# Down product of the first feed-forward: one Strassen-Winograd product behind the last gate and up chunk, instead of slices between the chunks

**Profile.** The page is one execution under the profiler, slowest core; times in us unless marked ns, Lnnn a source line. Parts: engine busy times, 40 slices in busy tenths (PEclk is TensorE's granted clock), DMA queues, the critical chain, the costliest instruction groups (busy, mean ns, idle before and its releaser), DMA issues. The chain is left out here.

```text
span 1143.2 us, 15562 instructions; the slowest of 8 cores (1139.7 to 1143.2 us)
## 1 busy us (share of the span) xinstructions
PE 1109.5 (97%) x6128; PEld 958.3 (84%) x6128; DVE 654.3 (57%) x962; ACT 418.1 (37%) x746; POOL 244.2 (21%) x174
## 2 busy tenths in 40 slices
PE   6999999999999999999999999899999999999996
PEld 5788888888888888888888776798999888989996
DVE  6976666666666666666666489556646344342202
ACT  6953333333333333333333255445544332330001
POOL 0343222233222233222233000201232311000001
PEclk9999999999999999999999999999999999999998
DMA  9602222221221221122111352411310310999930
GB/s 271 174 28 56 56 56 56 52 51 56 56 56 56 56 56 55 47 56 51 48 47 50 73 158 71 118 54 47 99 45 27 109 45 3 299 323 336 302 114 19
DMA packets 48536, 106.53 MB, mean 93 GB/s; under 512 B 5712, under 2 KB 18512, under 8 KB 48336
## 3 DMA queue, kind: packets, MB, share of 16 engines
q1 hardware_dynamic: 48464, 105.54, 31.3%
HBM read 103.39 MB, written 2.13 MB: 92 GB/s over the span
## 5 line engine op out<-in xcount | busy, mean ns | idle before, releaser
L886 PE MATMUL ps<-operands_a,op_hi 128*128 128x512 f32 x352 | 137.9, 392 | 8.0 <-DVE operands_a L1899 8.0
L1870 DVE TENSOR_TENSOR op_lo<-op_sum,op_hi 128x512 fp32r<-128x512 f32 x118 | 91.3, 787 | 94.8 <-POOL op_sum L2492 92.5
L887 PE MATMUL ps<-operands_a,op_hi 128*128 128x512 f32 x352 | 137.5, 391 | 0.0
L888 PE MATMUL ps<-operands_a,op_lo 128*128 128x512 f32 x352 | 137.4, 390 | 0.0
L886 PE MATMUL ps<-hidden_r,wdh 128*128 128x512 f32 x320 | 124.6, 389 | 0.0
L887 PE MATMUL ps<-hidden_r,wdh 128*128 128x512 f32 x320 | 124.5, 389 | 0.0
L888 PE MATMUL ps<-hidden_r,wdl 128*128 128x512 f32 x320 | 124.5, 389 | 0.0
L2498 POOL TENSOR_TENSOR hidden<-hidden,rstd 128x512 f32<-128x512 f32 x44 | 68.1, 1550 | 250.8 <-ACT hidden L1490 250.8
L2017 DVE TENSOR_TENSOR y<-ps,y 128x1024 f32<-128x1024 f32 x72 | 87.7, 1218 | 53.8 <-PE ps L888 53.8
L1445 ACT ACTIVATE hidden<-ps 128x512 f32<-128x512 f32 x80 | 47.9, 599 | 161.1 <-PE ps L888 159.8
L886 PE MATMUL ps<-operands_b,op_hi 128*128 128x512 f32 x240 | 93.4, 389 | 0.0
(11 more groups left out here) (279 smaller groups left out, 2185.7 us busy)
## 6 DMA issues: line engine op xcount, KB each, us to landing
w<-wg SPq DMA_DIRECT2D x22, 512.0 KB, 11.0
w<-wu SPq DMA_DIRECT2D x22, 512.0 KB, 11.5
w<-wd SPq DMA_DIRECT2D x22, 512.0 KB, 5.2
wd_raw<-wd SPq DMA_DIRECT2D x80, 128.0 KB, 2.3
a_raw<-wg SPq DMA_DIRECT2D x22, 256.0 KB, 4.1
a_raw<-wu SPq DMA_DIRECT2D x22, 256.0 KB, 5.1
op_sum<-wg SPq DMA_DIRECT2D x20, 256.0 KB, 4.3
op_sum<-wu SPq DMA_DIRECT2D x20, 256.0 KB, 2.6
```

The costliest lines, as they stand in the source:

```text
L886: pe.matmul(out, wa, xa, start=start, stop=False, skip_group_check=True)
L887: pe.matmul(out, wa, xb, start=False, stop=False, skip_group_check=True)
L888: return pe.matmul(out, wb, xa, start=False, stop=stop, skip_group_check=True)
L1870: dve.tensor_tensor(op_lo[:, op_slot(op), :, :], op_fp32(c, op), op_hi[:, op_slot(op), :, :].bitcast(F32), ALU.subtract).then_inc(op_ready, 1)
```

**Old kernel.**

| | before |
|---|---|
| time, median of 3 runs | 1145.84 us (1144.52 to 1146.44) |
| span of the profiled execution, slowest core | 1143.2 us |
| spans of the eight cores | 1139.7 to 1143.2 us |
| mean granted TensorE clock of the eight cores | 0.994 to 0.997 |
| PE busy, share of the span | 1109.5 us, 97% |
| VectorE (DVE) busy | 654.3 us, 57% |
| ScalarE (ACT) busy | 418.1 us, 37% |
| GpSimd (POOL) busy | 244.2 us, 21% |

**Task.**

```python
def swiglu(x, w_gate, w_up, w_down):
    return (jax.nn.silu(x @ w_gate) * (x @ w_up)) @ w_down

def encoder_layer(x, past, ...):
    h = x + 0.5 * rms_norm(swiglu(rms_norm(x, ff1_pre_g), ff1_w_gate, ff1_w_up, ff1_w_down), ff1_post_g)
    mix, rows = token_mixer(rms_norm(h, mix_pre_g), past, w_in, ...)     # two kinds of attention
    h = h + rms_norm(mix, mix_post_g)
    h = h + 0.5 * rms_norm(swiglu(rms_norm(h, ff2_pre_g), ff2_w_gate, ...), ff2_post_g)
    return rms_norm(h, final_g), rows
```

**Change tried.**

- The seven gate and up products of a chunk now follow one another without down slices; odd and even chunks use different halves of the eight PSUM banks (`chunk_bank`).
- The hidden values and their four Strassen sums (VectorE, `t_adds`) and the four sums of the down weights (GpSimd, `down_sums`) are written to DRAM as they are made, pair by pair (`keep_hidden`, `keep_sums`).
- Behind the last chunk the down product runs as seven products of quarters (`STAGES`), each over 11 pairs of chunks. A step (one pair of one stage) loads one weight block and one hidden block of 256 KB each into rings of 8 and 6 places. ScalarE makes both high parts, VectorE the low part of the hidden block and, in the first stage, of the weight block; from the second stage on (`POOL_FROM`) GpSimd makes the weight's low part. A step is 12 matmuls of 512 columns.
- Between steps come the copies and adds of the finished quarters; tile 0 of `y` is complete before the last stage, and its root, residual and split run beside that stage (steps 66 to 75). The bridge behind the last step does tile 1.
- The sums of squares are added on VectorE or GpSimd first, so that ten matmuls by ones are left of sixteen.

```diff
-PROGRAM = ["A12", "A11", "A22", 0, "S1", "S2", 1, "S4", "S3", 2, 3]
+PROGRAM = ["A11", "A12", "S1", "S2", "A22", "S4", "S3"]
...
+KPAIRS = HIDDEN // 2
+STAGES = [("A11", "B11"), ("A12", "B21"), ("S2", "T2"), ("A22", "T4"), ("S3", "T3"), ("S1", "T1"), ("S4", "B22")]
+STAGE_BANK = [4, 0, 4, 0, 4, 0, 4]
+STEPS_1 = len(STAGES) * KPAIRS
+RING_A, RING_B = 8, 6
+POOL_FROM = KPAIRS
...
@@ sync @@
+            def keep_sums(pair):
...
+                sp.dma_start(kept_a[pair, :, :], flat(sums_s)).then_inc(s_kept, 16)
+            def keep_hidden(c):
...
+                    sp.dma_start(kept_b[pair, :, TT:3 * TT], flat(h_gates(c))).then_inc(b2_kept, 16)
...
+                    sp.dma_start(kept_b[pair, :, 3 * TT:7 * TT], flat(sums_t)).then_inc(t_kept, 16)
...
+            for n in range(RING_B, STEPS_1):
+                load_b(n)
+                if n + 2 < STEPS_1:
+                    load_a(n + 2)
...
@@ tensor @@
-            def down_slice(c, i):
...
+            def step(s, k):
+                n = KPAIRS * s + k
...
+                for d in range(KH):
+                    c = slice(d * P, (d + 1) * P)
+                    last = split3(pe, ps[:, STAGE_BANK[s] + d, :], a_hi[:, c], a_lo[:, c], b_hi, b_lo,
+                                  start=k == 0 and not ONTO[s], stop=k == KPAIRS - 1)
+                last.then_inc(step_done, 1)
...
-                for item in program(c):
-                    if item in OPS:
-                        product(c, item)
-                    else:
-                        down_slice(c, item)
-            last_out()
+                for op in program(c):
+                    product(c, op)
+            for s in range(len(STAGES)):
+                for k in range(KPAIRS):
+                    step(s, k)
+                    if (s, k) == (5, 4):
+                        out_square_sum()
+            first_second_sum()
             first_values(0)
...
@@ scalar @@
+                for n in range(RING_B, STEPS_1):
+                    b_hi(n)
+                    if n + 2 < STEPS_1:
+                        a_hi(n + 2)
...
+                    elif n == 66:
+                        act.wait_ge(out_sums, 1)
+                        tile_root(2, ps[:, 4, :], 0)
+                    elif 67 <= n < 67 + KC:
+                        high(0, n - 67)
+                    elif n == 75:
+                        for k in range(KH, KC):
+                            square(1, k)
...
@@ vector @@
+            def t_adds(pair):
...
+                dve.tensor_tensor(sums_t[:, 2, :], b22, b12, ALU.subtract).then_inc(t_made, 1)
...
+                for n in range(RING_B, STEPS_1):
+                    b_lo(n)
+                    if n + 2 < POOL_FROM:
+                        a_lo(n + 2)
...
+                    elif n == 72:
+                        for d in range(KH):
+                            add_y(5, d, KH, 1, 3 * KH)
+                        for d in range(KH):
+                            add_y(5, d, 0, 1, KH)
+                    if 67 <= n < 67 + KC:
+                        resid_made(0, n - 67)
+                    if 68 <= n < 68 + KC:
+                        low(0, n - 68)
...
@@ gpsimd @@
+            def a_lo(n):
+                raw_a, lo, hi = a_places(n)
+                pool.wait_ge(a_high, n + 1)
+                pool.tensor_tensor(lo, raw_a, hi.bitcast(F32), ALU.subtract).then_inc(a_low_p, 1)
...
+            for n in range(POOL_FROM, STEPS_1 + 2):
+                if n < STEPS_1:
+                    a_lo(n)
+                if 67 < n - 2 - 1 < 67 + KC:
+                    second_add(n - 2 - 1 - 67)
```

More of the change, by code:

```diff
@@ L263 @@
 DOWN_BANKS = [0, 1, 4, 5, 6, 7, 2, 3]
[L266 to L306, removed]
+UNITS_2 = [(0, 1), (2, 3), (4, 5), (6,), (7,)]
+SUMS_AFTER = {3: [0], 5: [1], 7: [2, 3, 4]}
 def build_program(nc):
@@ L844, in _ @@
             sp.wait_ge(sq_ready, 3 * KC)
-            sp.wait_ge(sums, summed_n(1, KC - 1))
+            sp.wait_ge(sums, 1 + len(UNITS_2))
             sp.wait_ge(hq_ready, 1)
@@ new lines, in out_square_sum, with late_square_sums @@
+            def out_square_sum():
+                pe.wait_ge(out_sum, KC - 1)
+                pe.wait_ge(copied, COPIES + 4 * KH)
+                pe.matmul(ps[:, 4, :], ones[:], square_place(0, 0), start=True, stop=True).then_inc(out_sums, 1)
+            def late_square_sums():
+                pe.wait_ge(out_sum, KC - 1 + KH - 1)
+                pe.wait_ge(combined, SUMS + 5 * KH)
+                pe.matmul(ps[:, KC - 1, :], ones[:], late_square(KH), start=True, stop=False)
+                for q in range(2):
+                    pe.wait_ge(out_sum, KC - 1 + KH - 1 + q + 1)
+                    last = pe.matmul(ps[:, KC - 1, :], ones[:], late_square(2 * q), start=False, stop=q == 1)
+                last.then_inc(out_sums, 1)
@@ new lines, in square @@
+            def square(t, k):
+                if t == 0:
+                    act.wait_ge(combined, SUMS + k + 1)
+                    if k >= KH:
+                        act.wait_ge(out_sum, k - 3)
+                    out = square_place(0, k)
+                else:
+                    act.wait_ge(combined, SUMS + (4 * KH if k < KH else KH) + k + 1)
+                    if k < KH:
+                        act.wait_ge(r_ready, k + 1)
+                    out = late_square(k)
+                act.activation(out, y[:, k, tile(t)], ACT.Square).then_inc(out_sq, 1)
@@ new lines, in high @@
+            def high(t, k):
+                act.wait_ge(r_ready, KC * t + k + 1)
+                act.activation(xh[:, k, tile(t)], resid[:, k, tile(t)], ACT.Copy,
+                               scale=gains[:, KC * G_MIX_PRE + k:KC * G_MIX_PRE + k + 1]).then_inc(xh_ready, 1)
+                if t == 0:
+                    if k >= KH:
+                        act.wait_ge(second_sum, k - 3)
+                    out = square_place(0, k)
+                else:
+                    if k >= 4:
+                        act.wait_ge(sums, 2 + (k - 4) // 2)
+                    out = second_square(k)
+                act.activation(out, resid[:, k, tile(t)], ACT.Square).then_inc(sq_ready, 1)
@@ new lines, in last_chunk @@
+            def last_chunk():
+                c = HIDDEN - 1
+                copy_out(c, "g0")
+                gate_silu(c, 0)
+                a_hi(0)
+                a_hi(1)
+                copy_out(c, "u1")
+                a_hi(2)
+                a_hi(3)
+                copy_out(c, "g1")
+                a_hi(4)
+                a_hi(5)
+                b_hi(0)
+                b_hi(1)
+                gate_silu(c, 1)
+                b_hi(2)
+                b_hi(3)
+                copy_out(c, "u0")
+                act.preload_act_table_set(LN_EXP)
+                a_hi(6)
+                a_hi(7)
+                b_hi(4)
+                b_hi(5)
@@ L1537, in first_chunks, with bridge @@
+            def bridge():
+                for k in range(KH):
+                    square(1, k)
+                act.wait_ge(sums, 1)
+                tile_root(3, ps[:, 3, :], 0)
+                act.wait_ge(out_sums, 2)
+                tile_root(4, ps[:, KC - 1, :], 1)
+                for k in range(KC):
+                    high(1, k)
             def first_chunks():
@@ L1616, in _ @@
             chunk_first()
-            for c in range(FIRST + 1, HIDDEN):
+            for c in range(FIRST + 1, HIDDEN - 1):
                 chunk(c)
-            act.preload_act_table_set(LN_EXP)
-            for step in ACT_BRIDGE:
-                bridge(*step)
-                if step == ("high", 1, 2):
-                    act.wait_ge(sums, summed_n(0, KC - 1))
-                    tile_root(3, psC[:, 0, :], 0)
+            last_chunk()
+            down_stage()
+            bridge()
             act.activation(hq[:], resid[:, :, Q0:SLOTS], ACT.Copy).then_inc(hq_ready, 1)
-            act.wait_ge(sums, summed_n(1, KC - 1))
-            tile_root(3, psC[:, 1, :], 1)
+            act.wait_ge(sums, 1 + len(UNITS_2))
+            tile_root(5, psC[:, 1, :], 1)
             def v_high(pair, t):
@@ new lines, in low, with late_pair @@
+            def low(t, k):
+                c = tile(t)
+                dve.wait_ge(xh_ready, KC * t + k + 1)
+                g = KC * G_MIX_PRE + k
+                dve.scalar_tensor_tensor(xl[:, k, c], resid[:, k, c], gains[:, g:g + 1], xh[:, k, c].bitcast(F32),
+                                         ALU.mult, ALU.subtract).then_inc(x_ready, 1)
+            def late_pair(q):
+                dve.wait_ge(out_sq, KC + KH + 2 * q + 2)
+                a, b = late_square(2 * q), late_square(2 * q + 1)
+                dve.tensor_tensor(a, a, b, ALU.add).then_inc(out_sum, 1)
@@ L2066, in chunk_first, with last_chunk @@
-                op_low(n, "S4")
                 for t in range(NT):
                     hide(c, t)
-                for t in range(NT):
-                    hidden_lo(c, t)
-                down_low(n, 0)
-                op_low(n, "S3")
```

(40 more changed lines are left out.)

719 lines of the change are left out of this document (385 added, 334 removed).

**Estimate beforehand.** The prediction took TensorE's number of matmuls to set the time, as long as other engines keep up. Sum: 1145.8 - 29.8 - 5 + 9 - 4 + 2 = 1118 us, between 1109 and 1129 us.

**Effect.** Change in run time: +3.4%.

| | before | after |
|---|---|---|
| time, median | 1146.14 us (1144.52 to 1146.75) | 1185.24 us (1182.77 to 1187.39) |
| ratio, with its 95% interval | | 1.0344 (1.0328 to 1.036) |
| span of the profiled execution, slowest core | 1143.2 us | 1185.5 us |
| spans of the eight cores | 1139.7 to 1143.2 us | 1178.0 to 1185.5 us |
| mean granted TensorE clock, by core | 0.994 to 0.997 | 0.950 to 0.977 |

The kernel is 3.4% slower; the forecast was 1118 us, 2.4% faster. Four runs of each kernel stand behind the ratio. The times and ratios of the experiments leave out executions in which a whole die ran at a lower clock than the other.

What follows compares the result with a forecast made beforehand.

Steps and rivals of the forecast that it cites:

- The 132 matmuls that go: Down product: seven quarter products instead of eight, 924 matmuls instead of 1056, saving 29.8 us at 0.2257 us each.
- the sums by ones: Six sums by ones that go, put at 5 us saved, an estimate.
- the bridge: Behind the last step: 8.2 us without TensorE work before the change; with tile 0 ready, 4 us taken off.
- A chunk of 84 matmuls: Chunks: shrunk from 132 matmuls to 84, 19 us; VectorE's 13.5 us and eight GpSimd operations of about 1.3 us fit.
- 2 us for the chunks: First chunks: two more us may be lost there, added to the sum.
- The strongest way to a slower kernel: Chunks: GpSimd, VectorE and DRAM stores chain up, 2 us more in each of 19, about 1156 us; slower, chance 0.05.
- Nine microseconds of waiting in the last stage: Last stage: 12 us late over eight steps, about 18 with adds at step 72; rings absorb about 9, leaving 9.
- A turn: Last stage: low part, scaling, residual, high part, square and next high part together take 4.2 us against 2.71 of matmuls.
- VectorE and GpSimd as two free resources: Chunks and down product: added VectorE and GpSimd work must hide behind TensorE, low parts priced at 0.77 and 1.29 us.
- A full clock: Whole kernel: matmuls priced at 0.2257 us each, as measured at a full clock from 300 to 400 us.

Runs made afterwards that it cites:

- the four edits together: Changed kernel with DMA queue order, ScalarE and VectorE order, last-stage residual lag and first pair's sums all edited: 1155.98 us in the one run of six that counts.

**Why the prediction was wrong.**

The main cause, shown: TensorE was stopped by waits in the program order of the other engines, not by their amount of work. Every second chunk ScalarE waited for a 256 KB weight block that stood in the one DMA queue behind a 1 MB store and a 1 MB load. Behind that wait stood the silu and the PSUM copy that TensorE needed. With nothing but the order of those few operations turned round, the chunks of one core went from 421.7 to 390.4 us, although the block landed later than ever, 6.0 us after its issue. The kernel's time fell by 16 us only, since four cores still had the low clock. Three further costs came on top: a granted clock of 0.81 on pairs of neighbouring cores for some 160 us; the circle of waits in the last stage, 15 us; and an early stop of 8.2 us, made by GpSimd's first weight sums running beside VectorE. With edits against all of these waits together the kernel took 1139.1 us, where the kernel before took 1145.3 us on the same chip.

On the slowest core the chunks lay 57.2 us over their matmuls' time. Some 22 us were stops, 8.2 of them the early one; some 22 us went to the clock of 0.81 (382 matmuls in 100 us for 443, over 160 us), about 7 to half clock behind stops, and some 6 us are not placed. The cores that kept the full clock were no faster by it: their chunks took 421.7 to 427.5 us, those of the cores with 0.81 422.1 to 428.3 us, because the full-speed cores stood still more often. The two costs overlap, and the low clock shows as one of its own only where the stops are gone: with the queue, the order of the two engines, the last stage and the first pair's sums changed, the two cores that had it took 407 and 411 us for the chunks and the six others 386 to 394 us.

Point by point:

- *The 132 matmuls that go are worth 29.8 us, and the sums by ones 5, the bridge 4.* The last two held together: behind the down product 9.5 us came back, for 9 forecast; how they share it is not shown. A sum by ones takes 0.85 us of TensorE in the trace, six of them 5.1 us. The 29.8 us is right as the time of so many matmuls at a full clock, 0.2257 us each. It is a lower bound of the work, and nothing forces the kernel down to it.
- *A chunk of 84 matmuls, 19 us, holds VectorE's 13.5 us and eight GpSimd operations of 1.3 us, so these stretches stay bound by TensorE.* This is the step that failed. It compared sums of busy time with the time of a chunk. Such a sum says that an order without stops exists, not that the program has it. And in a sense the sum was right: with the order mended VectorE is busy 81 of 100 us and TensorE 99, though VectorE's work then comes to 15.6 us a chunk and not 13.5. What was to be asked is, for each bank that TensorE writes again, which instruction frees it, what stands ahead of that one on its engine, and what the foremost of those waits for. ScalarE's order was the same before the change, and it did not wait for the block then. VectorE's was not: the change put the block's low part ahead of the gate sum. And it took away slack: 48 matmuls of down slices a chunk, 10.8 us at 0.2257 us each, some of them between a copy and its need. It also put 2.75 MB of stores more for each pair of chunks on the same queue. How these three share the effect is argued from the program and not tested apart. The forecast had 2 us for the chunks; it was 57.2 on the slowest core.
- *The strongest way to a slower kernel: 2 us more a chunk, 1156 us.* The kind was named, GpSimd, VectorE and stores chaining up, with a chance of 0.05. Its size was near for the chunks of a core with a full clock: 50.6 us over the matmuls' time on such a core for the 38 of this rival. What it left out is the early stop and the clock, and the kind was only half right: the engines chained up by their order, not by their amount of work.
- *Nine microseconds of waiting in the last stage.* The mechanism was right, a circle through scaling, residual, high part, square and the next splits; the sizes were not. A turn was reckoned at 4.2 us and took 5.9. The forecast took VectorE's and GpSimd's prices from a trace in which the two hardly met. Side by side the scaling took 1.79 us for 0.68 and the residual 1.66 for 0.75, and with the weights' low parts taken off GpSimd they were 681 and 752 ns again. These two make up the difference of a turn. The down product was 33.7 us over its matmuls for 9 forecast: 14.2 us of stops in the last stage, 6.1 in two stops before it, and the rest largely the half clock behind each. With the work on each slice split over two steps the down product got about 15 us shorter.
- *VectorE and GpSimd as two free resources.* "SBUF — State Buffer" of the Trainium skill, section "Who interferes with whom", says that a VectorE instruction with two SBUF inputs contends with a GpSimd instruction that reads SBUF, since its second input comes through a read interface that the two share, and calls that port pair an exclusive lock. The trace agrees: the scaling of 1.79 us is near its own 0.68 and the 1.28 us GpSimd operation that started 0.04 us earlier, one behind the other, which would be 1.92.
- *A full clock.* The forecast took 0.2257 us a matmul everywhere, and no term stood for the clock. Behind a part of the stops the clock fell to 0.50, the 1.2 GHz level, for some 3.4 us, which costs about 1.7 us more: behind three of the eight regular stops on a core at full clock, and two of the five of over 1 us on the slowest core. The other part is the stretch at 0.81. From 140 to 240 us the slowest core ran 382 matmuls where the kernel before runs 443, without a single wait of TensorE.

What the 0.81 hangs on is settled only in part. Waits do not keep it up, since TensorE of the cores that had it stood still for none of the 100 us. Nor do the denser chunks bring it by themselves: other cores of the same execution ran them at 1.00, 436 matmuls in 100 us, and the kernel with all edits, the densest of all, did not have it (all cores 0.987 or more on average). Where a trace shows it, it began on both cores of a pair within 0.3 us, 7 to 11 us after the end of an early stop: at 84 us in the changed kernel, at 121 us with the four edits together, where a stop of 3.9 us had ended at 110 us, and at 141 us with the first pair's sums moved alone. It then lasted 160 to 164 us in every kernel. In the changed kernel, with its first stop of 8.2 us, it was there in every run, on one to two pairs of cores; with all stops before 140 us at 3.5 us or less it was in none of four. That speaks for the early stops. Against them as a simple cause speaks more than one thing. One stop of 5.8 us put into the kernel before did not bring it. With the first pair's sums moved, where the longest early stop was 11 to 13 us, only two of four runs had it, and there it came behind a later stop of 4 us. Other cores with the same stops kept the full clock. Besides, the two kernels that never had it, the one with all edits and the one with the stop put in, ran on another chip than the edits that had it; the changed kernel is not known to have run there, so the chip itself is a rival that is left. What decides, and why it takes two neighbouring cores, stays open.

The last 21 us between 1139.1 us and the forecast lie for the most part in the waits and half clock that are left: 14 to 23 us over the matmuls' time in the chunks, and 14 to 21 in the down product, for 2 and 9 forecast. No run takes them away.

**What to carry to other kernels.**

Before you count on "it fits", follow each buffer that the bottleneck engine needs back through the in-order engine that frees it: whatever may wait for a DMA must not stand ahead of it, and large stores and prefetches stand behind the small loads that are needed soon. Work removed from between two dependent steps is slack removed; price the change in stops, and give each stop of TensorE its own length and, where the trace shows the clock fall behind it, about 2 us more. A low clock and stops do not simply add up: a slower TensorE waits less. When work moves to GpSimd beside a VectorE that reads two SBUF operands, take both prices from a stretch where the two overlap.

**What the runs showed of the hardware.**

- **A clock of 0.81 on two neighbouring cores, for a limited time.** In the changed kernel it was granted on cores 0 and 1 and on cores 4 and 5 from 84 to 248 us, save for 3.4 us at 0.50, with TensorE busy 100 of 100 us from 140 to 240 us, and ended while the load went on. In six edits of that kernel it lasted 160 to 164 us too, wherever it began (at 84 to 87, 121 or 141 us). It costs less than the clock says: 382 matmuls in 100 us for 443 are 0.86. Before the change all eight cores ran their chunks at 1.00, 443 matmuls in 100 us. "TensorE: Matmul & The Clock Gate" of the Trainium skill, section "Seeing it yourself", tells of a peak-current limit that takes a whole die to 13/16 of the clock and holds it while the load lasts. The level agrees, 0.81. The rest does not: with the order of ScalarE and VectorE mended, cores 2, 3, 6 and 7 ran 432 to 436 matmuls from 140 to 240 us at 1.00 while their neighbours had 0.81, and it ended under load. The measurement decides for this kernel.
- **The price of a stop.** Behind a stop of 2.6 us the next matmuls start 0.43 us apart instead of 0.2257 for 3.4 us, behind one of 5.8 us for about 6 us. Other stops of about the same length, five of eight on one core, were not followed by it. One stop of 5.79 us made the whole kernel 8 us slower (1153.8 against 1145.3 us).
- **A small load behind large ones.** The same 256 KB load landed 2.9 us (median) after its issue with the queue's 2 MB moved behind it, 4.4 us with them ahead, and 6.0 us with them ahead and the chunks running faster, at 168 to 170 GB/s of traffic in place of 134 to 137.
- **VectorE beside GpSimd.** Low parts with both inputs in SBUF took 941 ns on average for 766 when GpSimd was busy 57 instead of 28 us in 100; in the last stage GpSimd's own operations went from 1.28 to 1.74 us.
